# A two-layer decoder trunk on one core: three norms transpose x itself and apply the tokens' factor as a row

## The diff under test

For the norms before the dense feed-forward, the second layer's attention and the router (`LATE`), TensorE transposes x itself, as soon as the gated additions are done. When the factor is known, two matmuls with the identity turn it into a row, the same on all partitions, and ScalarE copies it to `row`. VectorE multiplies each transposed chunk by its column gain and by the row, ScalarE adds the shift and rounds to `TH`, and VectorE forms `TL`. The squares carry a scale of 1/sqrt(1024), so that their sum is the mean; VectorE adds the halves and epsilon, and GpSimd has only the power left. A gated addition waits for its own bank instead of the whole unit. In the second layer xn is formed after the splits instead of before the transposes.

```diff
@@ GpSimd
                 parts = {"lat": ..., "sub": ...}.get(kind, [(0, 2, D)])
+                if (kind, l) in LATE:
+                    pool.wait_ge(mean_ready, late_of[(kind, l)] + 1)
+                    nc.gpsimd.tensor_tensor(rstd[:, r, 0:2], ms[:, r, 0:2], neg_half[:, 0:2], ALU.pow).then_inc(rstd_ready, 1)
+                    continue
                 pool.wait_ge(ssq_ready, r + 1)
-                if (kind, l) == ("h", 1) or kind == "f":
-                    nc.gpsimd.tensor_tensor(ssq[:, r, 0:2], ssq[:, r, 0:2], ssq[:, r, 2:4], ALU.add).then_inc(pool_step, 1)
-                    done += 1
-                    pool.wait_ge(pool_step, done)
@@ ScalarE: quarter_squares, evac_h, layer_attention
-                    ins = nc.scalar.activation(xn[:, t, cs], x[:, t, cs], ACT.Square, accum_out=...)
+                    ins = nc.scalar.activation(xn[:, t, cs], x[:, t, cs], ACT.Square, scale=D ** -0.5, accum_out=...)
...
+                if (kind, l) in LATE:
+                    act.wait_ge(token_row, late_of[(kind, l)] + 1)
+                    nc.scalar.activation(row[:], bank[0][:, 0:SEQ], ACT.Copy).then_inc(row_ready, 1)
+                    for i in range(4):
+                        s = sfill_of[(kind, l, i)]
+                        act.wait_ge(scaled, 4 * late_of[(kind, l)] + i + 1)
+                        for c in (2 * i, 2 * i + 1):
+                            ins = nc.scalar.activation(TH[:, c, :], h32[:, s % 2, (c % 2) * SEQ:(c % 2 + 1) * SEQ], ACT.Identity,
+                                                       bias=mod[:, l, base + c:base + c + 1])
+                            if c % 2 == 0:
+                                ins.then_inc(evacuated, 1)
+                        ins.then_inc(late_hi, 1)
+                    return
...
                 quarter_squares(("f", l), ...)
+                evac_h("f", l)
                 if l == 1:
-                    act.wait_ge(xn_ready, 8)
+                    act.wait_ge(xn_ready, xn_of[("f", 1)] + 1)
                     nc.scalar.activation(xn_part[0][:], xn[:], ACT.Copy).then_inc(xn_part_ready, 1)
-                evac_h("f", l)
@@ VectorE
+            def late_mean(kind, l):
+                r = rms[(kind, l)]
+                dve.wait_ge(ssq_ready, r + 1)
+                nc.vector.scalar_tensor_tensor(ms[:, r, 0:2], ssq[:, r, 0:2], EPS, ssq[:, r, 2:4], ALU.add, ALU.add).then_inc(mean_ready, 1)
+            def late_norm(kind, l):
+                def scale_fill(i):
+                    f, s = fill_of[(kind, l, i)], sfill_of[(kind, l, i)]
+                    dve.wait_ge(filled, f + 1)
+                    wait(dve, split_t, 2 * (s - 1))
+                    for c in (2 * i, 2 * i + 1):
+                        at = (c % 2) * SEQ
+                        ins = nc.vector.scalar_tensor_tensor(h32[:, s % 2, at:at + SEQ], bank[4 + f % 3][:, at:at + SEQ], mod_a[:, k, c:c + 1],
+                                                             row[:], ALU.mult, ALU.mult)
+                    ins.then_inc(scaled, 1)
+                def rest_fill(i):
+                    dve.wait_ge(late_hi, 4 * e + i + 1)
+                    for c in (2 * i, 2 * i + 1):
+                        ins = nc.vector.scalar_tensor_tensor(TL[:, c, :], h32[:, s % 2, at:at + SEQ], mod[:, l, base + c:base + c + 1],
+                                                             TH[:, c, :].bitcast(F32), ALU.add, ALU.subtract).then_inc(split_t, 1)
+                dve.wait_ge(row_ready, e + 1)
+                scale_fill(0)
+                for i in range(4):
+                    if i < 3:
+                        scale_fill(i + 1)
+                    rest_fill(i)
@@ VectorE: layer_attention (l == 1: late_mean("h", 1) first, then its weight split, then late_norm("h", 1))
-                    dve.wait_ge(unit_done, acc_last(("wo", l, nh)).done)
-                    gated_add(gate_a, [...], WO_ADDED[l][nh])
+                    gated_add(gate_a, [...], WO_ADDED[l][nh], [(first_done, FIRST_WO[l][nh]), (unit_done, acc_last(("wo", l, nh)).done)])
+                late_mean("f", l)
                 ...
-                normalise_x(("f", l))
-                for i in range(4):
-                    split_fill(("f", l, i), 2 * i, 2)
+                late_norm("f", l)
+                if l == 1:
+                    normalise_x(("f", 1))
@@ VectorE: gated_add, and its call after the dense feed-forward
+                        dve.wait_ge(*done[i])
...
-            dve.wait_ge(unit_done, Unit(("C", BLOCKS - 1)).done)
+                      [(first_done, FIRST_FFN + b) for b in range(3)] + [(unit_done, Unit(("C", BLOCKS - 1)).done)])
@@ TensorE
+            def late_fills(kind, l, added):
+                pe.wait_ge(x_added, added)
+                fill_tokens(kind, l, lambda t, c: x[:, t, c * P:(c + 1) * P], range(6))
+                pe.wait_ge(rstd_ready, r + 1)
+                for t in range(TILES):
+                    ins = nc.tensor.matmul(bank[0][:, t * P:(t + 1) * P], rstd[:, r, t:t + 1].to_broadcast([P, P]), ident, start=True, stop=True)
+                ins.then_inc(token_row, 1)
+                fill_tokens(kind, l, lambda t, c: x[:, t, c * P:(c + 1) * P], range(6, KC))
...
-            pe.wait_ge(evacuated, fill_of[("f", 0, 3)] + 1)
+            pe.wait_ge(evacuated, fill_of[("f", 0, 2)] + 1)
```

More of the change, by code:

```diff
@@ L241, in build @@
         dT = sb("dT", [P, 2, 2, NB])
+        row = at_offset("row", [P, SEQ], F32, mT_at + 16384)
         qk_at = top[0]
@@ L335, in build @@
         silu_c, ones_ready, cond_ready = sem("silu_c"), sem("ones_ready"), sem("cond_ready")
+        mean_ready, token_row, scaled, first_done = sem("mean_ready"), sem("token_row"), sem("scaled"), sem("first_done")
+        row_ready, late_hi = sem("row_ready"), sem("late_hi")
         lam_summed, lam_exped, angles, trig = sem("lam_summed"), sem("lam_exped"), sem("angles"), sem("trig")
@@ L363, in build @@
         acc_of = {g: q for q, g in enumerate(acc_groups)}
+        FIRST_WO, FIRST_FFN = [(1, 2), (6, 7)], 3
         WO_ADDED, FFN_ADDED = [(2, 4), (10, 12)], 8
@@ L382, in build @@
         sfill_of = {f: i for i, f in enumerate(split_fills)}
+        LATE = (("f", 0), ("h", 1), ("f", 1))
+        late_of = {e: i for i, e in enumerate(LATE)}
+        xn_of = {e: i for i, e in enumerate([("h", 0), ("lat", 0), ("sub", 0), ("lat", 1), ("sub", 1), ("f", 1)])}
         rms = {e: i for i, e in enumerate([("h", 0), ("lat", 0), ("sub", 0), ("f", 0), ("h", 1), ("lat", 1), ("sub", 1), ("f", 1), ("final", 1)])}
@@ L591, in quarter_squares @@
                     cs = slice(half * NB, (half + 1) * NB)
-                    ins = nc.scalar.activation(xn[:, t, cs], x[:, t, cs], ACT.Square, accum_out=ssq[:, rms[event], 2 * half + t:2 * half + t + 1])
+                    ins = nc.scalar.activation(xn[:, t, cs], x[:, t, cs], ACT.Square, scale=D ** -0.5,
+                                               accum_out=ssq[:, rms[event], 2 * half + t:2 * half + t + 1])
                 ins.then_inc(ssq_ready, 1)
@@ L938, in normalise_x @@
                 ins.then_inc(xn_ready, 1)
+            def late_mean(kind, l):
[3 more added lines that the diff above has]
+            def late_norm(kind, l):
+                e = late_of[(kind, l)]
+                k = 2 * l + (kind == "f")
+                base = 24 if kind == "f" else 0
+                def scale_fill(i):
[8 more added lines that the diff above has]
+                def rest_fill(i):
+                    s = sfill_of[(kind, l, i)]
+                    dve.wait_ge(late_hi, 4 * e + i + 1)
+                    for c in (2 * i, 2 * i + 1):
+                        at = (c % 2) * SEQ
+                        ins = nc.vector.scalar_tensor_tensor(TL[:, c, :], h32[:, s % 2, at:at + SEQ], mod[:, l, base + c:base + c + 1],
+                                                             TH[:, c, :].bitcast(F32), ALU.add, ALU.subtract).then_inc(split_t, 1)
+                dve.wait_ge(mod_ready, k + 1)
+                dve.wait_ge(row_ready, e + 1)
[4 more added lines that the diff above has]
+                    rest_fill(i)
             def split_fill(fill, chunk, n):
@@ L1035, in layer_attention @@
                 if l == 1:
+                    late_mean("h", 1)
                     dve_lo(dve, split_unit(h0 + 2))
@@ L1038, in layer_attention @@
                     bias_round(1)
-                normalise_x(("h", l))
+                    normalise_x(("h", l))
                 if l == 0:
@@ L1044, in layer_attention @@
                     dve_lo(dve, split_unit(0))
-                for i in range(4):
+                if l == 1:
+                    late_norm("h", 1)
+                for i in range(4 if l == 0 else 0):
                     split_fill(("h", l, i), 2 * i, 2)
-                    if l == 0 and i == 1:
+                    if i == 1:
                         dve_lo(dve, split_unit(1))
@@ L1102, in layer_attention @@
```

(41 more changed lines are left out.)

## The program it belongs to

```python
def rms_norm(x, g):
    return x * lax.rsqrt(jnp.mean(x * x, axis=-1, keepdims=True) + 1e-6) * g

for l in range(2):                         # x is 256 tokens x 1024, float32
    sh_a, sc_a, gt_a, sh_f, sc_f, gt_f = split(silu(c) @ w_ada[l] + b_ada[l])
    h = rms_norm(x, g_attn[l]) * (1 + sc_a) + sh_a
    x = x + (1 + gt_a) * token_mixer(h, ...)      # w_in, differential + latent attention, w_o
    h = rms_norm(x, g_ffn[l]) * (1 + sc_f) + sh_f
    y = swiglu(h, ...) if l == 0 else moe_ffn(h, ...)   # 8 experts, top 2
    x = x + (1 + gt_f) * y
return rms_norm(x, g_final)
```

## The kernel as it stood

| | before |
|---|---|
| median of 3 runs | 1423.5 us |
| the profiled execution's own time | 1423.39 us |
| its span | 1421.6 us |
| TensorE matmul busy | 1330.4 us (94%) |
| VectorE busy | 1057.6 us (74%) |
| ScalarE busy | 887.6 us (62%) |
| mean granted clock of TensorE | 0.962 |
| DMA | 402.69 MB, 283 GB/s |
| end of the last product, and start of the first product after it, first boundary | 189.4 us, 202.5 us |
| the same, second boundary | 416.8 us, 429.8 us |
| the same, third boundary (the router's products) | 581.2 us, 591.5 us |
| first product of the expert loop | 611.9 us |

### Its profile

One profiled execution on the slowest core, in us unless ns is written; L12 is line 12 of the kernel. 1 busy time (PEld: TensorE's weight loads), 2 busy tenths in 40 slices (PEclk: granted clock), 3 DMA queues, 4 the chain that ended last, 5 costly groups with the idle time before them and its releaser, 6 DMA issues.

```text
span 1421.6 us, 20279 instructions
## 1 busy us (share of the span) xinstructions
PE 1330.4 (94%) x6676; PEld 1061.9 (75%) x6676; DVE 1057.6 (74%) x1405; ACT 887.6 (62%) x1359; POOL 17.0 (1%) x29
## 2 busy tenths in 40 slices
PE   4999879999979998689999999999999999999995
PEld 1886757687759767578888788788788888887883
DVE  5745654444445356679899898998998998989987
ACT  2645543333435465567777777777777777777774
POOL 0000000000000000000000000000000000000000
PEclk9999889999989997889999999999999999999997
DMA  9967534868634570259999899999998898999970
GB/s 369 383 231 304 229 113 170 330 232 302 225 128 165 193 266 25 94 208 360 345 343 372 332 355 345 361 352 348 354 358 348 344 370 333 358 341 363 353 299 30
DMA packets 59115, 402.69 MB, mean 283 GB/s; under 512 B 6592, under 2 KB 8896, under 8 KB 11840
## 3 DMA queue, kind: packets, MB, share of 16 engines
q1 hardware_dynamic: 59072, 402.12, 74.8%
HBM read 400.26 MB, written 1.84 MB: 283 GB/s over the span
## 4 chain that ended last, share of the span: by engine, by line
PE 76%; DVE 5%; issue 3%; ACT 2%; DVEq 0%; POOL 0%; ACTq 0%; POOLq 0%
PE bank L1295 23%; PE bank L1297 22%; PE bank L1296 22%; PE bank L1313 2%; PE bank L1528 2%; PE bank L1617 2%; DVE w_lo L456 1%; ACT w_hi L450 1%; PE bank L1347 1%; PE bank L1396 1%; PE bank L1425 1%; PE bank L1629 1%; PE bank L1630 1%; PE bank L1409 0%; ACT h L609 0%
## 5 line engine op out<-in xcount | busy, mean ns | idle before, releaser
L456 DVE TENSOR_TENSOR w_lo<-raw,w_hi 128x1024 fp32r<-128x1024 f32 (+2 forms) x666 | 768.2, 1204 | 123.4 <-ACT w_hi L450 118.4
L450 ACT ACTIVATE w_hi<-raw 128x1024 fp32r<-128x1024 f32 (+2 forms) x666 | 653.0, 1041 | 72.6 <-PE bank L1297 70.6
L1295 PE MATMUL bank<-w_hi,xg_hi 128*128 128x512 f32 x704 | 284.6, 404 | 3.8 <-DVE xg_lo L1236 3.8
L1297 PE MATMUL bank<-w_hi,xg_lo 128*128 128x512 f32 x704 | 276.6, 393 | 0.0
L1296 PE MATMUL bank<-w_lo,xg_hi 128*128 128x512 f32 x704 | 275.4, 391 | 0.0
L1295 PE MATMUL bank<-w_hi,TH 128*128 128x512 f32 (+2 forms) x400 | 156.7, 392 | 2.9 <-ACT h L609 2.0
L1297 PEld LDWEIGHTS bank<-w_hi,xg_lo 128*128 128x128 f32 x704 | 132.7, 189 | 29.1
L1295 PEld LDWEIGHTS bank<-w_hi,xg_hi 128*128 128x128 f32 x704 | 132.9, 189 | 28.5 <-issue 3.9
L1296 PE MATMUL bank<-w_lo,TH 128*128 128x512 f32 (+2 forms) x400 | 153.4, 384 | 0.0
L1297 PE MATMUL bank<-w_hi,TL 128*128 128x512 f32 (+2 forms) x400 | 153.4, 383 | 0.0
L1296 PEld LDWEIGHTS bank<-w_lo,xg_hi 128*128 128x128 f32 x704 | 133.3, 189 | 25.4
(11 more groups left out here) (253 smaller groups left out, 1255.8 us busy)
## 6 DMA issues: line engine op xcount, KB each, us to landing
raw<-in_w_moe SPq DMA_DIRECT2D x266, 1024.0 KB, 4.8
raw<-in_w_static SPq DMA_DIRECT2D x103, 1024.0 KB, 6.5
raw<-in_w_static SPq DMA_DIRECT2D x8, 576.0 KB, 7.1
raw<-in_w_static SPq DMA_DIRECT2D x4, 768.0 KB, 16.0
x<-in_x SPq DMA_DIRECT2D x1, 1024.0 KB, 7.6
gate_a<-in_b_ada SPq DMA_DIRECT2D x2, 512.0 KB, 8.7
gate_f<-in_b_ada SPq DMA_DIRECT2D x2, 512.0 KB, 6.9
out<-xn SPq DMA_DIRECT2D x2, 512.0 KB, 2.7
```

The lines of the kernel that those rows point to most:

```text
L450: nc.scalar.activation(w_hi[:, u.hi_slot, hs], raw[:, u.slot, cs], ACT.Copy).then_inc(hi_ready, 1)
L456: nc.vector.tensor_tensor(w_lo[:, u.slot, cs], raw[:, u.slot, cs], w_hi[:, u.hi_slot, hs].bitcast(F32), ALU.subtract).then_inc(lo_ready, 1)
L1295: nc.tensor.matmul(dst, hi, wh, start=first, stop=False)
L1297: return nc.tensor.matmul(dst, lo, wh, start=False, stop=last)
```

## On the chip

Run time stayed within half a per cent, down by 0.44%.

The changed kernel took 1417.09 us (median of 7 runs, 1415.22 to 1421.59) against 1423.5 us (median of 7, 1421.99 to 1426.95). The ratio is 0.9956, 95% interval 0.9943 to 0.9969: faster by 6.3 us, with 4.4 to 8.1 us as the interval. The profiled execution of after took 1421.59 us, the longest of its seven.

The account below looks back on a forecast made before the run. The expert loop was taken as bound by TensorE's products with its DMA stream starting full, so savings ahead shift the end one for one: -3.4 - 2.0 + 2.1 = -3.3 us, giving 1420.2 us, range 1415.5 to 1424.5.

Parts of the forecast that it names:

- second boundary: End of the dense feed-forward: first projection product at 426.5 instead of 429.8, 3.3 us earlier, 2 us net after half clock.
- third boundary: End of the second output projection, ahead of the experts: normalisation behind all splits, subtraction ends near 599.0 instead of 596.9, 2.1 us lost.
- first boundary: End of the first output projection: shorter serial chain, dense products start near 199.1 instead of 202.5, 3.4 us saved.
- The earlier bank: First bank's earlier addition after the first output projection: gains nothing, since ScalarE's squares are already late.
- The giving back: Behind the dense feed-forward: starting earlier, some projection products probably run at half clock, 1.3 us given back.
- The strongest way to the other side: Each boundary's clock stays at half longer and each fill's VectorE, ScalarE, VectorE zigzag is half a microsecond slower: 1427 us.

## Afterwards

### Why the prediction was right in direction, and where its sum was not

The forecast was 1420.2 us, 3.3 us faster, from three boundaries: 3.4 us saved at the end of the first output projection, 2.0 us at the end of the dense feed-forward, 2.1 us lost ahead of the experts. It held a change within 0.3% likeliest. Measured were 1417.09 us and 6.3 us, a ratio of 0.9956 (0.9943 to 0.9969), inside the range of 1415.5 to 1424.5 us and beyond 0.3% at its middle.

The main cause of the measured gain is that each gated addition waits for its own bank. With that part alone in the kernel before, 6.4 us were gained (1418.24 us, ratio 0.9955); with everything else of the change and without that part, nothing (1424.84 us, ratio 1.0007, 0.9998 to 1.0016). The two ratios differ by 7.3 us. Of these the traces show 4.2: the second boundary is 2.3 us shorter, the attention behind it 2.3 us shorter for TensorE's clock, and the third boundary 0.4 us longer. So about half of what the earlier additions are seen to give is clock and not waiting, and 3 us of their gain are in no trace. The norms that transpose x save at the first boundary and lose it again, above all at the third: with the third norm alone put back, the kernel took 1413.82 us, 3.3 us less than the whole change.

The three boundaries measured apart gave less than the forecast and not more: 2.0 us saved at the first, 2.9 at the second with the attention behind it, 3.2 lost at the third, 1.7 us in all where the forecast had 3.3. That the total came out larger is luck as far as the forecast goes: 2.2 us came from a stage that it took as unchanged, and about 2 us are in no trace.

**The first boundary was to save 3.4 us.** It saved 2.0 (13.5 to 11.5 us between the starts of the last product and the first). The mechanism was right, the size not. The power on GpSimd had taken 0.70 us before; it took 1.61 us here, started 0.16 us behind VectorE's weight split, two subtractions of two SBUF operands each that ran from 195.53 to 197.88. That is 0.9 of the 1.4 us; the other 0.5 us are not traced. At the second boundary it also ran beside such a split and took 1.15 us; at the third, beside three short VectorE instructions of at most 0.23 us, 0.70 us. The Trainium skill ("SBUF — State Buffer", "SBUF: two separate sides") states that a VectorE operation with two SBUF inputs and a GpSimd operation that reads SBUF exclude each other on a shared pair of ports; the three durations agree with that, and TensorE's row product did start at 197.35, right behind the 1.61 us. No run took the split away. But one moved it: with the additions by bank alone in the kernel before, the split at this boundary ended 0.6 us earlier against the last product, and the GpSimd sum beside it took 0.63 us instead of 1.23 us, each time ending about 0.05 us behind the split. The one row that does not fit is at the third boundary, where a subtraction of two SBUF operands ran for 0.23 us inside the power's 0.70 us and was not held back to its end. The small step that forms the mean was placed ahead of the split, which is what makes the two meet.

**The earlier bank was to gain nothing at the first boundary.** It gained nothing in the changed kernel: with every addition waiting for the whole last unit again, that boundary took 11.51 us, the same. It does gain 0.6 us in the kernel before (12.89 us with the additions by bank alone), because there the earlier split lets go of GpSimd's sum, a step that the change takes off GpSimd.

**The second boundary was to give 3.3 us in start and 1.3 us back as half clock.** The first product came 2.7 us earlier relative to the last one. About 2 us of additions were to be hidden, and they began 2.0 us earlier against the last product. The giving back came as forecast: behind its first product the changed kernel ran 3.4 and 4.0 us at half clock, where the kernel before ran 0.2 and 0.5 us, about 1.7 us of lost time. Yet the attention as a whole was no slower (150.7 and 151.0 us against 151.1), because 41 us further on the kernel before had 3.4 us at half clock that the changed kernel has not in either trace, which returns 1.7 us. The forecast had no such term, and why that stretch is missing is not shown. Where the additions were not by bank the products behind the boundary ran at a granted clock of 0.50 and 0.60 for six microseconds, the later stretch was there too, and the second attention took 2.2 us more than before.

**The third boundary was to lose 2.1 us, because xn stands behind the splits.** It lost 3.2 us. With xn formed ahead of the scaling, one line moved, the boundary was 2.8 us shorter (31.56 us instead of 34.38), so the named cause is most of the loss, in the trace; the time did not resolve it (1417.1 us). The term was mis-sized in part because the splits took longer: the last ended 13.2 us after the last product's start, not the 12.5 us that the forecast's 593.3 us had implied, and ScalarE's copy and VectorE's subtraction followed, which makes 2.8 us. The other 0.4 us came behind the subtraction and were not traced.

**What the sum left out is the dense part**, 2.2 us shorter between its first and last product. The forecast took a stage without changed code as constant. In both traces of before, TensorE ran 5.6 and 6.2 us at half clock behind the first boundary and 3.4 us at the dense part's end, about 9.3 us in all; in those of after 4.3 and 4.6 us behind the boundary and none at the end. At half clock products of 512 columns started every 0.43 us, at full clock every 0.23 us, so about half of such a stretch is lost: (9.3 - 4.5) / 2 = 2.4 us is an estimate of the difference, near the 2.2. Five further kernels, with either part of the change or both, had no half clock at the end and 211.0 to 211.8 us; they too have the same pause of 1.5 us there, so the pause alone does not decide. One of them, without the additions by bank, was no faster than before, since it lost as much elsewhere. The means over whole runs lean the same way: the mean granted clock was 0.960 to 0.963 in 34 runs of before and 0.964 to 0.966 in six runs with the additions by bank alone. They cannot place it, though: the second profiled execution of before had 0.964 with that half clock in it. The Trainium skill ("TensorE: Matmul & The Clock Gate", "What's actually happening") says that the window in which activity is judged is free-running. That fits one pause meeting different clocks: in the two traces where the clock fell, it fell 0.05 and 0.36 us after TensorE had resumed from the pause. But why the kernel before shows it twice out of two, and the seven other traces never, stays open.

The strongest way to the other side was a clock that stays low for longer behind each boundary and a slower hand-over between VectorE, ScalarE and VectorE for each fill. It came in part. Behind the first boundary the clock returned earlier (4.3 and 4.6 us after the first product instead of 5.6 and 6.2), behind the second later (3.4 and 4.0 us instead of 0.2 and 0.5), and the later stretch that was missing made up for it.

Of the 6.3 us, 4.1 us are seen in the traces. The remaining 2 us are in no trace: both profiled executions of after (1421.59 and 1420.12 us) lie above its median of 1417.09 us, and those of before (1423.39 and 1422.97 us) slightly below its own. Their clocks differ too. The six other runs of after had a mean granted clock of 0.969 to 0.971, its profiled executions 0.964 and 0.962. So the faster runs of the changed kernel had more clock than its traces show; in which stage is not known.

### What to carry to other kernels

Where a serial chain starts from the last product, first release its inputs as each one is finished; here a few semaphore increments, one for each finished bank, were worth the whole net gain, about half of what the traces show of it as clock that TensorE kept. When a value moves off the path of one consumer, look for its other consumers: they may now stand at the end of the queue, and one moved line can tell. And measure the parts of a change apart: the whole gained 6.3 us, and with one of its three norms left as it was it gained 10.8 us.

### What was not expected of the hardware

- A GpSimd power over two elements of each partition took 0.70 us alone and 1.15 or 1.61 us while VectorE split a weight unit, a subtraction of two SBUF operands. A sum of the same size took 0.20 us alone, and 0.63 or 1.23 us beside the split, each time ending about 0.05 us behind it.
- TensorE's clock was decided by something that the local work does not show: at the same pause of the same length (resuming at 409.27 and 409.36 us) it fell to 0.50 for 3.4 us in one kernel and stayed at 1.00 in the other, which is worth half of that, 1.7 us.
- A boundary that got shorter gave 1.7 us back as half clock right behind it, and in the same kernel an equal stretch of half clock 41 us later was gone. The clock of one place cannot be read alone.
- The start of the kernel, ahead of any changed code, varied by 3.3 us (188.57 to 191.83 us to the last product ahead of the first boundary) over nine traces, more than most single parts of the change.
